# Routing lists moved behind parts of the gate/up products, combining products in four runs, and a buffer of its own for the turned gated rows

## The diff under test

The turned gated rows `hT`, until now in the arena, get the memory of the constants `ones` and `upper`, which become one tile. On TensorE the first list of a pass moves from the head of the stage behind the first eight steps of gate/up, and the second one behind steps 8 to 11; VectorE takes the second list after the first run of additions. The combining products, in runs of 3, 3 and 2 before, form runs of 3, 2, 2 and 1: the last one stands behind the turns of the gated rows and, for b = 1, behind the first two turns of gathered rows. The banks of the products now depend on b, and the waits for a free bank are worked out from them.

```diff
--- before.py
+++ after.py
@@ -104,8 +104,8 @@
         AR_N = 5 * N5 * T + KD * T + 2 * 33 * NJ + REST_N + 1440
         arena = sb("arena", [P, AR_N])
         ident = sb("ident", [P, P])
-        ones = sb("ones", [P, P])
-        upper = sb("upper", [P, P])
+        ones_upper = sb("ones_upper", [P, 2 * P])
+        ones, upper = ones_upper[:, 0:P], ones_upper[:, P:2 * P]
         vecs = sb("vecs", [P, 80])
         ffn_gain = sb("ffn_gain", [P, 2, KD // 2])
         early = sb("early", [P, 6 * NJ + 2 * NH * NS + 2 * P])
@@ -223,7 +223,7 @@
 
         c = Carver(arena, 0)
         head_slot = c(SLOT)
-        hT = Carver(arena, c.at)(KF, CAP)
+        hT = ones_upper[:, :].rearrange("p (a n) -> p a n", a=KF)
         comb = Carver(arena, c.at)(T)
         assert c.at + T <= x1_at
         c = Carver(arena, x1_at)
@@ -342,10 +342,15 @@
         DOWN = (2, 3)
 
 
-        C_BANKS = [(2, 3), (4, 5), (6, None), (2, 3), (6, None), (4, 5), (2, 3), (6, None)]
-        C_FREE_AT = [0, 0, 0, 2, 6, 4, 8, 10]
+        C_BANKS = (((2, 3), (4, 5), (6, None), (2, 3), (4, 5), (6, None), (4, 5), (6, None)),
+                   ((2, 3), (4, 5), (6, None), (2, 3), (4, 5), (6, None), (2, 3), (6, None)))
         F_BANKS = (4, 0, 4)
-        C_RUNS = (range(0, 3), range(3, 6), range(6, 8))
+        C_RUNS = (range(0, 3), range(3, 5), range(5, 7), range(7, 8))
+
+        def same_banks_before(s, b):
+
+            used = [p for p in range(s) if C_BANKS[b][p] == C_BANKS[b][s]]
+            return used[-1] + 1 if used else 0
 
         EIGHTHS = 8
         S5_TILES = {}
@@ -412,7 +417,7 @@
             return is_first(R) and isinstance(i, int) and b == 0
 
         def c_bank(s, h, b):
-            bank = C_BANKS[s][h]
+            bank = C_BANKS[b][s][h]
             return PB[1 - b] if bank is None else PB[bank]
 
         block = ctx.enter_context(nc.Block())
@@ -1279,8 +1284,8 @@
                     if s == 0:
                         pe.wait_ge(y_ready, x)
                         pe.wait_ge(comb_ready, x)
-                    elif C_FREE_AT[s]:
-                        pe.wait_ge(acc_added, x * 16 + (C_FREE_AT[s] - 16))
+                    elif same_banks_before(s, b):
+                        pe.wait_ge(acc_added, x * 16 + (2 * same_banks_before(s, b) - 16))
                     g, m = divmod(s, 4)
                     for h in range(2):
                         ins = pe.matmul(c_bank(s, h, b)[:, 0:T], y_parts[g][halves[h], m * P:(m + 1) * P], comb[halves[h], :],
@@ -1293,16 +1298,17 @@
                 t = i + R * 17
                 combines = not first_stage(R, i, b)
                 if b == 0:
-                    list_of(lists, i * 2 + AHEAD, True)
                     pe.wait_ge(xgT_ready, t * 4 + 4)
                 if not (is_first(R) and isinstance(i, int)):
                     pe.wait_ge(acc_added, x * 16 - 16)
                 gate_up(i, b, R, range(0, 8))
                 if b == 0:
-                    list_of(lists + 1, i * 2 + (AHEAD + 1), True)
+                    list_of(lists, i * 2 + AHEAD, True)
                 if combines:
                     combine(x, b, C_RUNS[0])
                 gate_up(i, b, R, range(8, 12))
+                if b == 0:
+                    list_of(lists + 1, i * 2 + (AHEAD + 1), True)
                 if combines:
                     combine(x, b, C_RUNS[1])
                 gate_up(i, b, R, range(12, 16))
@@ -1319,13 +1325,15 @@
                 if b == 1:
                     for p in range(2):
                         pe.wait_ge(gathered[p], i * 16 + (R * 17 + 2) * 16)
-                    pe.wait_ge(acc_added, x * 16 - 4)
+                    pe.wait_ge(acc_added, x * 16 - 6)
                     for q in range(2):
                         turn_rows(t + 1, q)
+                if combines:
+                    combine(x, b, C_RUNS[3])
 
                 pe.wait_ge(hT_ready, x + 1)
                 if combines:
-                    pe.wait_ge(acc_added, x * 16 - 2)
+                    pe.wait_ge(acc_added, x * 16 - (8 if b == 0 else 2))
                 for half in range(2):
                     pe.wait_ge(slot_loaded[DOWN[half]], x * 16 + 16 * (FILLS[DOWN[half]] + 1))
                     for k in range(KF // 2):
@@ -1878,14 +1886,17 @@
                     places(i * 2 + AHEAD)
                     take_list(lists, 0)
                     places(i * 2 + (AHEAD + 1))
+                if combines:
+                    add_sums(x, b, C_RUNS[0])
+                if b == 0:
                     take_list(lists + 1, 1)
                 if combines:
-                    add_sums(x, b, C_RUNS[0])
                     add_sums(x, b, C_RUNS[1])
                 dve.wait_ge(sg_ready, x + 1)
                 TTo(sg[0:CAP, :], sg[0:CAP, :], PB[b][CAP:P, :], ALU.mult).then_inc(h_made, 1)
                 if combines:
                     add_sums(x, b, C_RUNS[2])
+                    add_sums(x, b, C_RUNS[3])
                 if b == 1:
                     for q in range(4):
                         take_rows(i + (R * 17 + 1), q)
```

## What the kernel has to compute

```python
def _hier_moe(x, w_coarse, b_coarse, w_fine, b_fine, w_gate, w_up, w_down):
    xs = x.reshape(n, d)                                  # n = T tokens, d = 2048
    p_grp = jax.nn.softmax((xs @ w_coarse + b_coarse).astype(f32), axis=-1)
    pg, grp = lax.top_k(p_grp, 1)                         # one of 4 groups
    fl = (xs @ w_fine + b_fine).astype(f32).reshape(n, N_EXPERT_GROUPS, EXPERTS_PER_GROUP)
    fl_sel = jnp.take_along_axis(fl, grp[:, :, None], axis=1)[:, 0]
    wt, idx = lax.top_k(jax.nn.softmax(fl_sel, axis=-1), EXPERT_TOP_K)     # two of its 8 experts
    wt = wt / jnp.sum(wt, axis=-1, keepdims=True) * pg
    eidx = grp * EXPERTS_PER_GROUP + idx
    gate = jnp.zeros((n, N_EXPERTS), f32).at[jnp.arange(n)[:, None], eidx].add(wt)
    hg = jnp.einsum('nd,edf->nef', xs, w_gate)            # f = 512
    hu = jnp.einsum('nd,edf->nef', xs, w_up)
    act = jax.nn.silu(hg) * hu * gate.astype(x.dtype)[:, :, None]
    out = jnp.einsum('nef,efd->nd', act, w_down)
```

## Baseline

| what | value |
|---|---|
| time, median of 3 runs (lowest to highest) | 1719.21 us (1716.81 to 1721.0) |
| time of the profiled execution | 1716.81 us |
| its span | 1715.0 us |
| TensorE busy | 1582.8 us (92%) |
| VectorE busy | 747.1 us (44%) |
| DMA, gigabytes per second over the span | 289 |
| granted TensorE clock, mean | 0.98 |
| first and last gate/up matmul | 701.6 us, 1674.4 us |

### Its profile

The page is one execution under the profiler, slowest core; times in us unless marked ns, Lnnn a source line. Parts: engine busy times, 40 slices in busy tenths (PEclk is TensorE's granted clock), DMA queues, the critical chain, the costliest instruction groups (busy, mean ns, idle before and its releaser), DMA issues.

```text
span 1715.0 us, 22140 instructions
## 1 busy us (share of the span) xinstructions
PE 1582.8 (92%) x8462; PEld 908.6 (53%) x8462; DVE 747.1 (44%) x1886; ACT 217.9 (13%) x485; POOL 247.2 (14%) x365
## 2 busy tenths in 40 slices
PE   5999999799989997799999999999999999999997
PEld 5877777577767785344344344344434434434334
DVE  6699999766653214123233232232323323223223
ACT  2010121433330001000000000000000000000002
POOL 1166565433300000000000000000000000000000
PEclk9999999899998998899999999999999999999999
DMA  9434333435416834299999999999999999999981
GB/s 280 150 99 148 99 104 133 134 103 160 129 41 204 312 140 193 87 420 401 400 413 416 400 403 428 398 409 424 420 400 421 417 396 405 428 407 402 422 374 54
DMA packets 117341, 496.18 MB, mean 289 GB/s; under 512 B 11596, under 2 KB 87580, under 8 KB 90916
## 3 DMA queue, kind: packets, MB, share of 16 engines
q1 hardware_dynamic: 112532, 489.16, 73.1%
q0 software_dynamic: 3040, 5.64, 1.3%
q10 hardware_dynamic: 1712, 0.61, 0.2%
HBM read 499.12 MB, written 9.50 MB: 297 GB/s over the span
## 4 chain that ended last, share of the span: by engine, by line
PE 54%; DMA 9%; DVE 3%; ACT 2%; issue 1%; SPq 0%; DVEq 0%; ACTq 0%; POOLq 0%
PE banks L1271 22%; PE banks L1335 12%; DMA arena<-in_w_up_dram 9%; PE banks L1213 7%; PE banks L1286 5%; PE banks L1257 2%; PE banks L1259 1%; PE banks L1317 1%; PE banks L1243 1%; DVE early L1886 1%; ACT early L773 1%; PE banks L922 1%; PE banks L1180 0%; DVE early L1841 0%; PE banks L1163 0%
## 5 line engine op out<-in xcount | busy, mean ns | idle before, releaser
L1862 DVE TENSOR_TENSOR arena<-arena,banks 128x280 f32<-128x280 f32 x496 | 184.8, 439 | 217.2 <-PE banks L1286 216.3
L1271 PE MATMUL banks<-arena 128*64 128x512 f32 x1024 | 237.0, 611 | 3.0 <-DMA arena<-in_w_up_dram 3.0
L1335 PE MATMUL banks<-ring,arena 128*64 128x512 f32 x1024 | 230.3, 597 | 10.2 <-ACT arena L775 10.2
L1271 PE MATMUL banks<-ring,arena 128*64 128x512 f32 x1024 | 229.4, 595 | 0.6 <-DMA ring<-in_w_up_dram 0.6
L952 PE MATMUL banks<-arena,ring 128*128 128x280 f32 x768 | 186.2, 401 | 3.1 <-DMA ring<-in_w_in_dram 3.1
L877 POOL DMA_INDIRECT arena<-x_rows,idx_tok x34 | 32.0, 940 | 1076.7 <-DVE idx_tok L1846 1076.7
L952 PEld LDWEIGHTS banks<-arena,ring 128*128 128x128 f32 x768 | 144.3, 190 | 43.0 <-issue 6.3
L1271 PEld LDWEIGHTS banks<-arena 128*64 128x64 f32 x1024 | 75.4, 139 | 135.1 <-issue 134.8
L1271 PEld LDWEIGHTS banks<-ring,arena 128*64 128x64 f32 x1024 | 72.2, 137 | 139.0 <-issue 139.0
L1286 PE MATMUL banks<-arena 64*128 64x280 f32 x992 | 142.2, 416 | 0.0
L1335 PEld LDWEIGHTS banks<-ring,arena 128*64 128x64 f32 x1024 | 70.4, 137 | 133.9 <-issue 129.4
(11 more groups left out here) (345 smaller groups left out, 1693.2 us busy)
## 6 DMA issues: line engine op xcount, KB each, us to landing
ring<-in_w_down_dram SPq DMA_DIRECT2D x64, 2048.0 KB, 16.4
arena<-in_w_gate_dram SPq DMA_DIRECT2D x32, 2048.0 KB, 23.5
arena<-in_w_up_dram SPq DMA_DIRECT2D x32, 2048.0 KB, 27.9
ring<-in_w_gate_dram SPq DMA_DIRECT2D x32, 2048.0 KB, 24.6
ring<-in_w_up_dram SPq DMA_DIRECT2D x32, 2048.0 KB, 29.1
ring<-in_w_in_dram SPq DMA_DIRECT2D x20, 2048.0 KB, 8.6
ring<-in_w_out_dram SPq DMA_DIRECT2D x8, 2048.0 KB, 11.7
ring<-in_s_w_glu_dram SPq DMA_DIRECT2D x2, 2048.0 KB, 8.6
```

The lines of the kernel that those rows point to most:

```text
L1271: ins = pe.matmul(PB[b][at:at + CAP, :], xgT[:, k, b * CAP:(b + 1) * CAP], slot(s, KD // 2)[:, kk, :], start=(k == 0), stop=(k == KD - 1))
L1335: ins = pe.matmul(PB[2 + cc // 2][at:at + CAP, :], hT[:, f, :], slot(DOWN[half], KF // 2)[:, k, cc * 512:(cc + 1) * 512], start=(f == 0), ...
L1862: TTo(accT[:, k, :], accT[:, k, :], c_bank(s, h, b)[:, 0:T], ALU.add).then_inc(acc_added, 1)
```

## Measured

Run time stayed within half a per cent, down by 0.49%.

| what | before | changed |
|---|---|---|
| time, median of 20 runs each | 1721.44 us | 1714.18 us |
| lowest to highest | 1714.29 to 1726.94 | 1707.69 to 1718.69 |
| time of the profiled execution | 1716.81 us | 1709.94 us |
| its span | 1715.0 us | 1708.1 us |
| waits of the gate/up products for weights, 780 to 1680 us | 3.6 us | 30.3 us |

The ratio of changed to before is 0.9951, with an interval of 0.9939 to 0.9964. That is 7.3 us between the medians and 8.4 us by the ratio (0.0049 x 1721.44). Of the six executions of the kernel without the gathered rows (last experiment) one was slow, 1873.51 us at a granted clock of 0.841 instead of 0.98 or more, and it is left out of that kernel's time.

What follows compares the result with a forecast made beforehand. The prediction took the DMA transfer of the weights, with no idle time left, as the bound: of about 37 us saved on TensorE nearly all becomes waits and perhaps 4 us stays, giving 1715 us, range 1708 to 1721.

Steps and rivals of the forecast that it cites:

- The bound: Expert stages: DMA share of 1.00 or 1.01, so nearly all of TensorE's 37 us becomes gate/up waits for weights.
- what stays: DMA idleness at the beginning, 5.4 us from 720 to 780 us; earlier released slots win back perhaps 4 us.
- The part of the fourth run: Stages b = 0: the last combining product fills the wait for the turned rows, up to 9.7 us.
- The sum for TensorE: TensorE alone gains about 37 us, 2.2%: 27.9 us of list mask waits and up to 9.7 us for turned rows.
- The pace of the weights: Two expert stages need 61.4 us for their weights by the windows, 402 GB/s with gathers and 428 GB/s without.
- The other side: Paired additions delay the new runs, or later gathers slow weight loads by 0.5%, some 5 us: 1724 us; slower chance 0.10.

Runs made afterwards that it cites:

- last experiment: Changed kernel with the gathers' bound set to 0, so no token row beyond token 0 is copied; 1669.4 us, ratio 0.969 to the kernel before.

## Looking back

### Why the prediction was right, and what in it was off

**The bound.** The prediction said that the removed waits of TensorE, some 37 us, would nearly all turn into waits of the gate/up products for their weights, because the DMA engines were already at a share of 1.00. That held, and it is the main cause of the measured outcome: the change saves TensorE time, but the transfer of the weights is nearly full and lets only about a fifth of it become time. The waits for an up weight rose from 3.6 to 30.3 us while the list and turned-row waits, 37.6 us, vanished. With the down loads halved in both kernels the same change was worth 38.7 us (1714.62 to 1675.95 us) instead of 7.3 us (1721.44 to 1714.18 us).

**The direction and the time.** The forecast was faster, 1715 us in a range of 1708 to 1721; measured were 1714.18 us, a ratio of 0.9951 with the interval 0.9939 to 0.9964. That 1715 us lies within 1 us of the measured time is partly luck: the prediction started from 1719.21 us, the median of three runs, where 20 runs gave 1721.44 us, and took off about 4 us where the change took off 7.3 us. The two misses, 2.2 us and about 3 us, nearly cancel.

**The size of what stays.** The prediction took about 4 us, from DMA idle time at the beginning; measured were 7.3 to 8.4 us, so this term was too small. Its mechanism shows: from 720 to 1000 us the profiled execution of the changed kernel moved some 2.5 MB more than that of the kernel before (380 instead of 372 GB/s over 60 us, 417 instead of 408 over 220 us). At 417 GB/s that is an estimated 5.9 us; about 0.6 us of it is an earlier start that has nothing to do with the change (694.00 instead of 694.58 us for the first turned rows). From 1300 to 1600 us it moved less, 409 instead of 411 GB/s, which gives back some 1.5 us.

What the prediction left out is the end, where no weights are waited for any more and TensorE's saving counts again. How much that is, the profiled executions do not settle: the lead was 6.6, 4.0, 7.6 and 8.1 us at the SiLU activations of the 29th to 32nd expert (one activation per expert, behind its gate/up products) and 6.9 us at the end. From the 30th to the 32nd activation the changed kernel took 59.04 us and the one before 63.06 us, but of these 4 us only the list's wait, 1.97 us, and the wait for the turned rows, 0.68 us, are the change's; 1.7 us are products at a lower clock in the kernel before (8.78 instead of 7.09 us for 32 products), and these belong to that one execution. So the end as the reason for the missing 3 us is argued and not shown.

**The part of the fourth run.** The prediction counted up to 9.7 us of TensorE time for the product that fills the wait for the turned rows. This step failed. With the lists left in their old place, and only the products in runs of 3, 2, 2 and 1 with the buffer of the turned rows, the kernel took 1722.58 us against 1721.78 us (ratio 0.9996, 0.998 to 1.0012), and a pass 61.23 instead of 61.35 us. A pair of products costs 0.68 us by itself and saves only 0.48 us where it is taken from a run of three, and the stages b = 1 had no wait to fill. With the lists moved and nothing else, the kernel took 1716.31 us, ratio 0.9954 (0.9935 to 0.9973), which is the gain of the whole change within the intervals.

**The sum for TensorE.** "About 37 us" is close to the 38.7 us with halved loads and to some 35 us by the passes (61.35 less 59.04 us, 15 times), yet not term by term: the lists were worth 2.1 us a pass (61.35 to about 59.25 us in the passes of the kernel with the lists alone in which weights were in store), more than their wait of 1.97 us, and the run only 0.2 us on top of it.

**The pace of the weights.** The prediction put the floor of a pass at 61.4 us, from the pace that the kernel before had. This floor was too low. Between the 11th and the 29th expert the changed kernel needed 62.4 us a pass ((1576.19 - 1014.97) / 9), low clock behind two waits included. The kernel before, at 61.35 us a pass early on, used up a store of loaded weights too, as the growing landing time of its down weight shows (10.0 to 19.3 us); its passes later took 61.9 us ((1582.74 - 1087.85) / 8), with 1.9 us of waits for weights and one stretch of low clock among them. The 402 GB/s of the stage with the gathers count the gathered rows as well, so they are above the rate of the weights.

**The other side.** A slower kernel was to come from additions that hold up the new runs, or from later gathers that collide with the loads. Neither cost what was feared: 1000 to 1300 us moved 412 GB/s in both kernels, 1300 to 1600 us 409 instead of 411 GB/s, and the idle time ahead of the combining products is 0.7 us in all on the page of the changed kernel.

### What to carry to other kernels

When an engine is busy for 94% of a stage and the DMA share is 1.00 too, look at the landing times over the run before costing a saved wait: if they grow and the first waits for data have appeared, the saving lasts only while loaded data is in store and perhaps again at the very end. A quick test is to halve some of the loads in both versions; if the difference jumps (here from 7 to 39 us), the transfer is what to work on. Filling a short wait with a piece cut out of a longer run is worth the difference of what the piece costs in the two places, which here was 0.1 to 0.2 us a pass for a wait of 0.65 us.

### What the runs showed of the hardware

**Small gathers cost the weight stream far more than their bytes.** In one pass of the changed kernel, the view of the DMA queues shows for the 17 us with both gathers (1067 to 1084 us):

```profile
q1 hardware_dynamic: 384, 5.67, 93.2%
q0 software_dynamic: 157, 0.42, 9.4%
```

and for the 39.1 us behind them (1084 to 1123.1 us):

```profile
q1 hardware_dynamic: 1137, 16.55, 99.5%
```

The columns are packets, MB and share of the engines' time. The weights ran at 5.67 / 17 = 333 GB/s beside the gathers and at 16.55 / 39.1 = 423 GB/s without them: 1.5 MB of weights, 3.6 us, were lost to 0.42 MB of rows. With the bound of the gathers set to row 0, so that they copy no other row, 22 us with two gathers (1060 to 1082 us) have the weights at 9.34 / 22 = 425 GB/s:

```profile
q1 hardware_dynamic: 644, 9.34, 100.2%
q0 software_dynamic: 160, 0.00, 0.4%
```

That kernel took 1669.4 us, 45 us less than the changed kernel, and every wait for weights was gone. The Trainium skill, DMA: Bandwidth & Descriptors, section SWDGE vs HWDGE vs iDMA, states that the two kinds of queue feed different internal queues of each DMA engine and that the engine takes them in turn. That agrees with gathers and loads sharing the engines' time here (93.2% and 9.4%); why the loss is larger than the 9.4%, no run here shows. The same page, section Specifications, puts the fabric ceiling at the SBUF ports at 435 GB/s; the traces here have 428 GB/s over 30.5 us without gathers in the kernel before.

**A wait for weights can cost more than itself.** In the changed kernel one wait of 3.08 us for an up weight ended at 1091.03 us:

```profile
1091.03 8.56 PE L1276 MATMUL banks<-ring,arena 128*64 128x512 f32 x32 [3.08 <-DMA ring<-in_w_up_dram]
```

The 32 products behind it took 8.56 us instead of 7.09 us, and the granted clock (the eighth column) was 0.62 in the 4 us from 1091 us, part of them at 1.2 GHz, and 1.00 after that. Busy times of PE, PEld, DVE, ACT and POOL stand ahead of it, DMA share and GB/s behind it:

```profile
1091.00:1095.00 4.00, 3.97 (x12) 1.42 (x14) 0.00 (x0) 0.00 (x0) 0.00 (x0) 0.62 0.96 410
1095.00:1099.50 4.50, 4.50 (x22) 1.38 (x18) 0.00 (x0) 0.00 (x0) 0.00 (x0) 1.00 1.02 433
```

It does not follow each time, nor from the length of the wait alone. A wait of 2.51 us left the products at 7.09 us and one of 2.15 us did not; a third case, behind 3.31 us, took 8.47 us:

```profile
1027.53 7.09 PE L1276 MATMUL banks<-ring,arena 128*64 128x512 f32 x32 [2.51 <-DMA ring<-in_w_up_dram]
1401.15 8.78 PE L1276 MATMUL banks<-ring,arena 128*64 128x512 f32 x32 [2.15 <-DMA ring<-in_w_up_dram]
```

The wait for the list's mask does the same at times: in the kernel with the products in four runs and the lists in their old place, two early passes at a clock of 0.95 and 0.97 took 64.52 and 62.81 us instead of 61.2 us:

```profile
782.77:847.29 64.52, 61.60 (x300) 25.88 (x300) 18.67 (x49) 4.31 (x9) 1.87 (x2) 0.95 1.00 410
847.29:910.10 62.81, 59.94 (x300) 25.29 (x300) 18.68 (x49) 4.31 (x9) 1.87 (x2) 0.97 0.97 391
```
